# Recurrent stage of a hybrid decoder trunk: next pair's rows loaded one after the other, bonus sums cut in two, two exponentials put earlier

### Which function is being tuned?

```python
kk = heads(k * W['rw_k_k'][j])
kk = kk / jnp.maximum(jnp.sqrt(jnp.sum(kk * kk, axis=-1, keepdims=True)), 1e-12)
k = k * (1.0 + (a - 1.0) * W['rw_k_a'][j])
decay = jnp.exp(-jnp.exp(heads(w)))
y, s = rwkv7_scan(rh, decay, kh, vh, -kk, kk * ah, wkv0)
...
def step(S, inp):
    rt, wt, kt, vt, at, bt = inp
    sa = jnp.einsum('bhij,bhj->bhi', S, at)
    S = S * wt[:, :, None, :] + sa[..., None] * bt[:, :, None, :] + vt[..., None] * kt[:, :, None, :]
    return S, jnp.einsum('bhij,bhj->bhi', S, rt)
...
y = y + jnp.sum(rh * kh * W['rw_r_k'][j], axis=-1, keepdims=True) * vh      # the bonus
```

### Which lines change?

- `load_core` waits, before it issues R, until K has landed, and before V until R has. After V it waits until V has landed, and only then come `load_gate` and `load_states`. SP's loop of seven turns is written out.
- DVE's `key_scale` waits for K alone, `bonus_in` for R, `bonus` for V.
- PE's `bonus` sums only the first 512 columns, and does so in level 5, behind `p1(5)`; `bonus_rest` sums the other 576 where `bonus` stood, behind the product with the inverse.
- ACT's `exponents` is taken apart. `key_root` (the exponential of RN, with a drain ahead) follows `key_log` in level 4; `decay_before` (EPP) follows level 5; `decay_after` (EP, C) stays ahead of the scan.
- The first pair is prepared in the same steps in the same order as before.

```diff
@@ SP: load_core, and the loop
                 for m, name in rows:
+                    if t is w and name != "K":
+                        sp.wait_ge(rkv_land, n * 48 + (16 if name == "R" else 32))
                     sp.dma_start(t[name], scratch[m, bass.ds(n, 1)].rearrange("a p t -> p (a t)")).then_inc(rkv_land, 16)
...
-            with sp.Fori(0, KT - 1) as i:
+            for i in range(KT - 1):
                 sp.wait_ge(rw_mm, i * 4 + 2)
                 load_lora(i + 1)
                 sp.wait_ge(rkv_used, i + 1)
                 sp.wait_ge(pool_made, i * 3 + 2)
                 load_core(i + 1)
+                sp.wait_ge(rkv_land, i * 48 + 96)
                 sp.wait_ge(ws_tr, i + 1)
                 load_gate(i)
                 load_states(i + 1)
@@ ACT
-            def exponents(n, t=w):
-
+            def key_root(t=w):
+
+                act.drain()
                 f(t["RN"], t["RN"], ACT.Exp, scale=-0.5, bias=TEN_LN2).then_inc(rw_act, 1)
+
+            def decay_before(n, t=w):
+
                 act.wait_ge(pool_made, n * 3 + 1)
                 f(t["EPP"], t["EPP"], ACT.Exp)
+
+            def decay_after(t=w):
+
                 f(t["EP"], t["C"], ACT.Exp)
                 act.drain()
                 f(t["C"], t["C"], ACT.Exp, scale=-1.0).then_inc(rw_act, 1)
...
                         if lv == 4:
                             key_log(n)
+                            key_root()
+                        if lv == 5:
+                            decay_before(n)
...
                 if n is not None:
-                    exponents(n)
+                    decay_after()
@@ DVE
-            def key_scale(n, rows=48, t=w):
+            def key_scale(n, rows=16, t=w):
...
                 v.wait_ge(pool_made, n * 3 + 1)
+                v.wait_ge(rkv_land, n * 48 + 32)
                 v.scalar_tensor_tensor(out=t["LW"], in0=t["R"], scalar=cur[:, 6:7], in1=t["K"],
                                        op0=ALU.mult, op1=ALU.mult).then_inc(rw_dve, 1)
...
                 v.wait_ge(rw_mm, n * 4 + 4)
+                v.wait_ge(rkv_land, n * 48 + 48)
                 tt(w["BON"], bank(5, T), w["V"], ALU.mult).then_inc(rw_dve, 1)
@@ PE
             def bonus(n):
 
                 pe.wait_ge(rw_dve, n * 8 + 6)
-                wide5(headones[:, :], w["LW"]).then_inc(rw_mm, 1)
+                wide5(headones[:, :], w["LW"], spans=SPANS[:1])
+
+            def bonus_rest():
+
+                wide5(headones[:, :], w["LW"], spans=SPANS[1:]).then_inc(rw_mm, 1)
...
                         if lv == 3:
                             key_norm(n)
+                        if lv == 5:
+                            bonus(n)
...
                 if n is not None:
-                    bonus(n)
+                    bonus_rest()
```

More of the change, by code:

```diff
@@ L1249, in first_pair @@
                     key_log(0, w0)
-                    act.drain()
-                    exponents(0, w0)
+                    key_root(w0)
+                    decay_before(0, w0)
+                    decay_after(w0)
             act.wait_ge(rest_mm, 1)
```

### Where does the old version spend its time?

How to read it: one execution, slowest core, us unless ns; L and a number is a source line. 1 busy time by engine, 2 the same in 40 slices (tenths; PEclk the granted TensorE clock), 3 DMA queues, 4 the chain that set the end, 5 groups by cost and what they waited for, 6 DMA issues and landing times.

```text
span 3952.8 us, 83373 instructions
## 1 busy us (share of the span) xinstructions
PE 3671.2 (93%) x36021; PEld 3390.0 (86%) x36021; DVE 1706.3 (43%) x2324; ACT 1200.2 (30%) x1752; POOL 348.6 (9%) x497
## 2 busy tenths in 40 slices
PE   7998989889999999989999888888888999999988
PEld 7786869688999999987899766666688999999988
DVE  4555556536222222364424445555436222222362
ACT  4343433224111112131223345445424211111141
POOL 2202030501000000012200011111101000000010
PEclk9999999999999999999999999989999999999999
DMA  2323241411111111101222101100011111111102
GB/s 91 98 71 102 58 117 31 136 50 34 47 43 45 42 48 43 54 29 33 77 88 95 50 27 30 48 27 27 7 52 33 43 43 49 43 43 43 54 27 72
DMA packets 314174, 212.64 MB, mean 54 GB/s; under 512 B 26472, under 2 KB 298526, under 8 KB 313822
## 3 DMA queue, kind: packets, MB, share of 16 engines
q1 hardware_dynamic: 300144, 172.01, 14.7%
q0 software_dynamic: 9152, 21.77, 2.0%
q10 hardware_dynamic: 4526, 13.66, 0.9%
HBM read 177.00 MB, written 30.38 MB: 52 GB/s over the span
## 4 chain that ended last, share of the span: by engine, by line
PE 77%; DVE 8%; issue 6%; ACT 4%; DVEq 1%; POOLq 1%; ACTq 1%; PEld 1%; DMA 0%; POOL 0%; PEldq 0%; SPq 0%
PE ps L2030 75%; ACT big L758 2%; DVE xa L1615 1%; PEld ps L2030 1%; ACT ring L758 1%; DVE big L1745 1%; DVE big L1309 1%; DVE ring L1309 1%; POOLq L626 0%; DVE big L1511 0%; ACTq L901 0%; DVE small L1485 0%; DVE h_hi L1309 0%; PE ps L2604 0%; DVEq L1487 0%
## 5 line engine op out<-in xcount | busy, mean ns | idle before, releaser
L2030 PE MATMUL ps<-h_hi,wparts 128*128 128x364 f32 (+1 forms) x4800 | 982.0, 330 | 10.0 <-DVE h_lo L1309 8.8
L2030 PEld LDWEIGHTS ps<-h_hi,wparts 128*128 128x128 f32 x4800 | 824.1, 188 | 13.0 <-issue 11.8
L2030 PE MATMUL ps<-x_hi,wparts 128*128 128x364 f32 (+1 forms) x3552 | 731.8, 330 | 1.5 <-ACT accum L758 1.5
L2030 PE MATMUL ps<-x_lo,wparts 128*128 128x364 f32 (+1 forms) x3264 | 678.0, 330 | 19.7 <-DVE h_hi L1309 16.5
L2030 PEld LDWEIGHTS ps<-x_hi,wparts 128*128 128x128 f32 x3552 | 610.5, 188 | 2.9 <-ACT accum L758 2.1
L2030 PEld LDWEIGHTS ps<-x_lo,wparts 128*128 128x128 f32 x3264 | 561.1, 188 | 27.0 <-issue 17.8
L758 ACT ACTIVATE wparts<-ring 128x1024 fp32r<-128x1024 f32 x220 | 221.3, 1008 | 838.5 <-PE ps L2030 825.7
L2030 PE MATMUL ps<-h_lo,wparts 128*128 128x364 f32 (+1 forms) x2016 | 460.9, 329 | 0.0
L758 ACT ACTIVATE big<-ps 128x360 f32<-128x360 f32 (+11 forms) x356 | 208.7, 616 | 741.0 <-PE ps L2030 447.2
L1309 DVE TENSOR_TENSOR wparts<-ring,wparts 128x1024 fp32r<-128x1024 f32 x220 | 256.7, 1167 | 332.4 <-ACT wparts L758 313.3
L2030 PE MATMUL ps<-big 64*64 64x64 f32 (+6 forms) x7096 | 313.5, 257 | 43.0 <-ACTq L901 23.2
(11 more groups left out here) (277 smaller groups left out, 3498.2 us busy)
## 6 DMA issues: line engine op xcount, KB each, us to landing
ring<-in_mlp_up SPq DMA_DIRECT2D x64, 512.0 KB, 4.0
ring<-in_mlp_down SPq DMA_DIRECT2D x64, 512.0 KB, 3.7
ring<-in_w_in_even SPq DMA_DIRECT2D x28, 512.0 KB, 4.9
rkv_scratch<-big ACTq DMA_DIRECT2D x24, 544.0 KB, 2.7
big<-rkv_scratch SPq DMA_DIRECT2D x22, 544.0 KB, 4.8
big<-in_cache_k SPq DMA_DIRECT2D x160, 64.0 KB, 2.0
big<-in_cache_v SPq DMA_DIRECT2D x130, 64.0 KB, 1.9
ring<-in_ple_gate SPq DMA_DIRECT2D x16, 512.0 KB, 3.7
```

The source lines that it names most:

```text
L2030: return pe.matmul(out, lhsT, rhs, start=start, stop=stop, skip_group_check=True)
```

### What were the times without the change?

| what | before |
|---|---|
| median of three runs | 3963.93 us |
| the profiled execution | 3954.34 us, span 3952.8 us |
| PE busy | 3671.2 us (93%) |
| DVE, ACT, POOL busy | 1706.3, 1200.2, 348.6 us |
| chain that ended last, by engine | PE 77%, DVE 8%, issue 6%, ACT 4% |
| recurrent stage, 2204 to 2822 us | PE busy 536.67 of 618.00 us, granted clock 0.95 |
| before it, and after it | granted clock 0.98 and 0.98 |

### What was expected?

PE, busy for 93% of the span, bounds the kernel, losing time in pauses and low clock. Loads -29.1 us and the rest +1 give -28.1: 3963.93 becomes 3935.8, so 3936 us, range 3918 to 3962.

### Faster or slower?

Faster: a run takes 0.78% less time than it did.

The changed kernel takes 3931.34 us, median of six runs, against 3953.99 us of the kernel before beside it: a recorded ratio of 0.9922 (95% interval 0.9909 to 0.9934). A second comparison, with the experiments, gave 3925.34 us against 3961.25, and 0.9913 (0.9900 to 0.9927). The recorded ratio isn't the quotient of the two medians: that is 0.9943 in the first comparison (22.7 us) and 0.9909 in the second (35.9 us), so the size of the gain is known less well than that there is one. 3936 us were predicted, as the likeliest single outcome, with a gain over the 0.5% that a measurement can tell. The profiled execution took 3930.56 us, its span 3929.0 us.

A forecast was written before the change was run, and what follows sets the result against it.

The forecast's parts named there:

- Loads: Level 1 of turns 0, 1, 4, 5: loads one by one let PE's code through, ending pauses and low clock; gain 29.1 us.
- a low clock that only moves: Sign of being wrong: the low clock behind level 1 merely moves to another part of the turn; no size given.
- The residual pause: PE's pause in level 1 was to shrink to that of turn 2, 0.39 us.
- Bonus: Level 5: 512 of 1088 bonus columns moved into PE's wait for DVE's masks; operands 0.7 us sooner per turn.
- They cost nothing there: The 512 bonus columns, 1.01 us, fit in level 5, where PE stands 1.49 us for DVE's masks.
- +1: Net of bonus and exponentials: about +0.1 us a turn, taken as +1 us for seven turns.
- Exponentials: ACT's exponentials moved: level 5 copies 0.9 us late, 3.6 us off ACT's way to the scan, chunk 4 holding it.
- The new wait at chunk 4: In the scan, PE was to stop at chunk 4 for DVE's sum, about 1.5 us.
- the pause of level 1 is not the loads' doing: Rival, chance 0.15: level 1's batch may use code faster than it comes; nothing gained from loads, 3965 us.
- 407 packets in rows 7: Data packets moved from 2304.85 to 2310.5, before q8's first code packet; read as loads holding up PE's code.
- Half of it: Rival, chance 0.17: in two of four turns code meets R's load, pause stays above 1 us, clock falls; 3950 us.
- the slower case: Rival, chance 0.06: level 5's wait before the product grows to 1.9 us and the clock falls there; 3989 us.

The follow-up runs named there:

- e1: Kernel before with SP's loads of K, R and V one by one and DVE's three waits, ACT and PE unchanged: 3934.55 us, ratio 0.9943.
- e6: The change with ACT's exponentials back where they were, so loads one by one and bonus cut only, against the kernel before: 3929.63 us, ratio 0.9928.
- e3: Kernel before with 32 matmuls added at the start of PE's program, shifting its code by half a packet: 3948.77 us, ratio 0.9976.
- e4: Kernel before with own semaphores for K, R, V and the loads, still in a row, issued after PE's transposes of the states: 3935.99 us, ratio 0.9940.
- e8: Kernel before with own semaphores for K, R and V, DVE waiting for K alone, loads still in a row: 3959.76 us, ratio 1.0006.
- e11: The changed kernel with 32 matmuls added at the start of PE's program, shifting its code by half a packet: 3924.17 us, ratio 0.9909.

### Why was the prediction right, and where it was wrong?

**Loads: the mechanism right, the term too large.** In place of 29.1 us they gave 22.6 (20.7 in the turns of e1's profile). The step that was mis-sized is the value of a freed turn: the mean of turns 2, 3 and 6, 67.80 us, holds one fall in level 5 and one at the scan. In e1 turns 0, 1, 4 and 5 take 69.1 us on the mean, each with a fall, which makes 23.9 us for the four; and turns 2, 3 and 6, where nothing was to change, give back 3.2 us, since there are now three falls and not two in them and one is longer. In the change itself turns 0, 1, 4 and 5 take 65.6, 68.7, 67.7 and 70.5 us, where 67 to 69 were forecast. The clock is at its upper level through levels 1 and 2 of all seven, as forecast. That the clock has more than one place to fall in a turn was known for turn 3 but not put into the sum. The prediction's own sign of being wrong, a low clock that only moves, shows in part: the low stretches of the seven turns sum to 58.0 us before, 30.7 in e1, 13.7 in the change and 3.4 in its second profile. The residual pause, 0.39 us forecast, is 0.57, 0.52 and 0.69 us in level 1 of turns 1, 3 and 5 and 0.54 in level 2 of turn 4. In turns 3 and 4 the code packet came 1.8 and 1.7 us after PE had entered the block ahead of it, behind 138 and 130 data packets, nearly all of one load (144): so it still waits out a load that is in flight, but one and not three.

**Bonus: right in waits, wrong in clock.** 7 x 0.7 = 4.9 us were forecast to be won ahead of the operands. In e6, where ACT's exponentials still hold the scan, the wait for ACT takes up what comes sooner, and it grows by 4.3 us (2.06 to 2.70 us in a turn). "They cost nothing there" was also taken to mean that they are worth nothing there; with the wait filled the clock fell less often in level 5. With that the other parts gave some 8 to 12 us beside the loads by the recorded ratios (0.9943 to 0.9922 or 0.9913), and 8.0 and 13.7 by the turns of the profiles, where the sum had +1; the intervals of e1 and the first comparison overlap, so this size is uncertain. The two errors nearly cancel, and the kernel before of the comparison had a median of 3953.99 us, 9.9 below the 3963.93 that the sum started from. That 3936 came so close is in part luck.

**Exponentials.** The copies of level 5 are late as forecast, and PE's wait is 1.83 us where 0.97 + 0.9 was worked out. Turn 2, ACT:

```profile
2409.49 1.11 ACT L761 ACTIVATE big<-big 128x1088 f32<-128x1088 f32 x1
2410.65 1.28 ACT L761 ACT_TABLE_LOAD   x1
2411.94 1.20 ACT L761 ACTIVATE big<-big,cst 128x1088 f32<-128x1088 f32 x1
2413.05 1.06 ACT L761 ACTIVATE ring<-ps 128x512 f32<-128x512 f32 x2
```

The wait for ACT at the scan's start is 0.53 us, below 0.6 as forecast. The new wait at chunk 4, forecast at 1.5 us, is 1.16, 0.78 and 1.22 us in turns 0, 3 and 4. In the other four there is none, since a pause for code stops PE for 1.0 to 1.3 us just ahead of the scan. Turn 0, PE:

```profile
2262.86 0.69 PE L2046 MATMUL ps<-big 64*64 64x64 f32 x32 [1.16 <-DVE big L1323]
```

**Rivals.** That the pause of level 1 is not the loads' doing is refuted by e1, e3 and e4: moving the loads takes it away, and moving PE's code moves it. By the Trainium skill's rule in "DMA: Bandwidth & Descriptors", section "Queues, rings and completion order", code would wait for about one packet, and the page's packet is a run of descriptors on one engine, typically 9 to 17. What the DMA view counts as packets is smaller: a load alone makes 144, an estimated nine for each of the 16 engines if they share it evenly, and keeps the queues moving for 2.4 us (K in turn 1 of the change, 2299.08 to 2301.48). So the prediction's count of 407 packets in rows 7 doesn't contradict the rule by itself. In turns 0, 1, 4 and 5 of the kernel before the code came 2.1 to 2.5 us after PE had entered the block of 256 records ahead of it, about what one load takes, and in turns 2 and 6, with the three loads under way too, after 0.8 and 0.7 us. In turn 1 of e4 it came after 3.4 us and behind nearly all of three loads, which one packet of that size doesn't explain. When PE asked for it isn't in the trace, so these runs don't settle the rule. "Half of it" didn't happen: in turns 3 and 4 the packet met a load, but the pause stayed at 0.52 and 0.54 us and the clock held there. Of the slower case the mechanism is there and its price is not: behind the longer wait ahead of the product the clock fell in turns 3 and 5 of the change (waits of 1.66 and 1.80 us), and not in all, and for 3.4 us, not for as long as behind level 1. Turn 3:

```profile
2495.36:2498.77 3.41, 3.41 (x64) 3.11 (x64) 0.00 (x0) 0.99 (x2) 0.00 (x0) 0.50 0.02 5
```

**Open.** What decides in which turn the clock falls behind a wait of the same length isn't settled: two executions of the changed kernel had two falls in level 5 and none. Nor did a run try to take away the pauses for code ahead of the scan, where no load travels.

### What carries over to other kernels?

Where an engine stands for "issue" in the middle of work whose data it has, look at the instruction queue's packets and at what travels then; shifting the program by half a packet is a cheap test, and keeping a large load away from the stretch of short instructions was the cure here. Price a freed stretch with the next place where the clock can fall, and fill the longest standing there first. Work moved ahead to cover a wait must leave the copies that the bottleneck needs where they were: here one level earlier was free, and the same level cost 0.7 to 0.9 us a turn.

### What did the runs show of the hardware?

- PE ran dry at the same point of a block of 256 records each time: with 193 of them done, in all 102 "issue" pauses of 0.45 us or more in the seven turns of the fourteen profiles, by count of all PE records. It went on 2.2 to 2.9 us after the start of the next code packet.
- A code packet that came 3.4 us after PE had entered the block ahead of it cost 0.27 us where PE ran 512-column matmuls (e4, turn 1), and one that came 2.1 us after it cost 2.04 us where PE ran 64x64 ones (e3, turn 3).
- Pauses of 1.08, 1.43 and 1.63 us in level 1 left the clock up (e3), pauses of 2.04 us and more there, and one of 1.76 (e8, turn 4), were followed by 6.8 to 13.7 us at half clock.
- 32 matmuls in unused time ahead of the first work didn't lengthen the run measurably (e11 against the change).
